# Hybrid decoder layer on eight cores: the core's own input rows are loaded and scaled earlier or later in two instruction orders

### What is the reference?

```python
proj = x @ w_in                                  # q k v | indexer qi ki wi | gate_b gate_c h
q, k, qi, ki = rope(q), rope(k), rope(qi), rope(ki)
score = sum_h wi[h] * relu(qi[h] @ ki.T / 8)     # causal; the 256 best keys of each query are kept
attn = softmax(q @ k.T / 8 over the kept keys) @ v
conv = gate_b * causal_dwconv3(gate_c * h)
mixed = concat(rms_norm(attn), rms_norm(conv)) * gains
x1 = layer_norm(alpha * x + mixed @ w_out)       # alpha * x: the term that the change moves
out = layer_norm(alpha * x1 + (silu(x1 @ w_gate) * (x1 @ w_up)) @ w_down)
```

### What was edited?

SyncE issues `x_mine` no longer ahead of b's chunks but behind a new wait for the end of b's products, and the chunks wo4, wo5, c0 and c1, then conv_x and the rest, stand behind it in the same queue. ScalarE waits for it and scales it right after it has copied b out, ahead of the high parts of wo4 and wo5 (`highs(AT["c", 0])`) and of q, and no longer between the copy of v7 and the convolution copies.

```diff
-            for c in range(AT["q", 2], AT["b", 0]):
+            for c in range(AT["q", 2], AT["wo", 4]):
                 load(c)
+            sp.wait_ge(proj_ready, UNIT["b"] + 1)
             sp.dma_start(x_mine[:], x_rows).then_inc(mine_loaded, 16)
-            for c in range(AT["b", 0], AT["c", 2]):
+            for c in range(AT["wo", 4], AT["c", 2]):
                 load(c)
             sp.wait_ge(proj_ready, UNIT["v3"] + 1)
             sp.dma_start(conv_x[:].rearrange("p k s -> p (k s)"), conv_in).then_inc(conv_x_loaded, 16)
...
             copy_out("b")
+            act.wait_ge(mine_loaded, 16)
+            act.activation(x_mine[:], x_mine[:], ACT.Copy, scale=ALPHA).then_inc(mine_scaled, 1)
             highs(AT["c", 0])
             turned_high("q")
...
             copy_out("v6")
             copy_out("v7")
-            act.wait_ge(mine_loaded, 16)
-            act.activation(x_mine[:], x_mine[:], ACT.Copy, scale=ALPHA).then_inc(mine_scaled, 1)
             conv_copy(0)
             conv_copy(1)
             exponentials(0)
```

### Where does the old version spend its time?

One profiled execution on the slowest core, in us unless ns is written; L12 is line 12 of the kernel. 1 busy time (PEld: TensorE's weight loads), 2 busy tenths in 40 slices (PEclk: granted clock), 3 DMA queues, 4 the chain that ended last, 5 costly groups with the idle time before them and its releaser, 6 DMA issues.

```text
span 306.7 us, 4420 instructions; the slowest of 8 cores (304.0 to 306.7 us)
## 1 busy us (share of the span) xinstructions
PE 292.1 (95%) x1632; PEld 249.0 (81%) x1632; DVE 242.1 (79%) x365; ACT 174.5 (57%) x253; POOL 105.1 (34%) x89
## 2 busy tenths in 40 slices
PE   8789999999999999999999999999999999999990
PEld 8568997758888888888998998988888888888880
DVE  0667794799999999999945556758998888988946
ACT  3466745764555241732148667468788777777710
POOL 1053029995089963600139928730000000000001
PEclk9999999999999999999999999999999999999997
DMA  6999926005930216930097479985999999999301
GB/s 162 283 316 301 224 89 205 3 3 173 309 135 2 77 60 171 314 135 2 3 315 232 128 209 343 318 300 191 296 323 322 339 323 341 326 309 323 137 0 68
DMA packets 17749, 62.21 MB, mean 203 GB/s; under 512 B 2240, under 2 KB 2496, under 8 KB 17728
## 3 DMA queue, kind: packets, MB, share of 16 engines
q1 hardware_dynamic: 17728, 61.93, 63.8%
HBM read 61.40 MB, written 0.52 MB: 202 GB/s over the span
## 4 chain that ended last, share of the span: by engine, by line
PE 82%; DVE 5%; DMA 4%; POOL 3%; issue 3%; ACT 2%; DVEq 0%; POOLq 0%; ACTq 0%
PE banks L626 27%; PE banks L577 11%; PE banks L579 11%; PE banks L578 11%; PE banks L680 5%; PE banks L772 4%; DMA raw_b<-wstream 2%; PE banks L762 2%; DMA raw<-wstream 2%; PE banks L623 2%; DVE scores L1248 1%; PE banks L651 1%; PE banks L637 1%; PE banks L696 1%; PE banks L700 1%
## 5 line engine op out<-in xcount | busy, mean ns | idle before, releaser
L626 PE MATMUL banks<-w_hi,x_hi 128*128 128x512 f32 x144 | 57.3, 399 | 3.2 <-DVE x_lo L450 1.7
L626 PE MATMUL banks<-w_hi,x_lo 128*128 128x512 f32 x144 | 57.4, 399 | 0.0
L443 ACT ACTIVATE w_hi<-raw 128x1024 fp32r<-128x1024 f32 (+2 forms) x55 | 54.3, 1028 | 5.0 <-PE banks L626 2.1
L626 PE MATMUL banks<-w_lo,x_hi 128*128 128x512 f32 x144 | 56.7, 394 | 0.0
L452 DVE TENSOR_TENSOR w_lo<-raw,w_hi 128x1024 fp32r<-128x1024 f32 (+2 forms) x40 | 47.5, 1223 | 4.2 <-ACT w_hi L443 3.9
L452 POOL TENSOR_TENSOR w_lo<-raw,w_hi 128x1024 fp32r<-128x1024 f32 x15 | 36.7, 2476 | 14.5 <-ACT w_hi L443 12.7
L1261 DVE TENSOR_SCALAR_CACHE_REDUCE mask<-scores,small 128x1024 bf16<-128x1024 f32 x31 | 39.6, 1279 | 1.0
L1128 POOL TENSOR_TENSOR small<-small 128x1 f32<-128x1 f32 x4 | 3.6, 907 | 105.2 <-DVE small L1357 99.5
L577 PE MATMUL banks<-w_hi,x_hi 128*128 128x512 f32 x88 | 35.6, 405 | 0.7 <-DVE x_lo L1381 0.7
L626 PEld LDWEIGHTS banks<-w_hi,x_hi 128*128 128x128 f32 x144 | 27.1, 188 | 10.8 <-DVE x_lo L450 2.3
L579 PE MATMUL banks<-w_hi,x_lo 128*128 128x512 f32 x88 | 34.6, 393 | 0.0
(11 more groups left out here) (173 smaller groups left out, 592.4 us busy)
## 6 DMA issues: line engine op xcount, KB each, us to landing
raw<-wstream SPq DMA_DIRECT2D x61, 512.0 KB, 9.0
raw_b<-wstream SPq DMA_DIRECT2D x21, 512.0 KB, 9.7
raw_s<-wstream SPq DMA_DIRECT2D x16, 512.0 KB, 9.7
raw_b<-xs SPq DMA_DIRECT2D x5, 512.0 KB, 7.9
raw<-wqi SPq DMA_DIRECT2D x4, 520.0 KB, 9.8
raw_s<-xs SPq DMA_DIRECT2D x2, 512.0 KB, 10.3
gains<-norms SPq DMA_DIRECT2D x2, 512.0 KB, 15.9
conv_x<-conv_in SPq DMA_DIRECT2D x1, 520.0 KB, 8.1
```

Source lines behind the costliest of these rows:

```text
L443: act.activation(high, whole, ACT.Copy).then_inc(w_high, 1)
L626: mm = pe.matmul(dst, row, part, start=first, stop=last)
```

### How long did it take before?

| what | value |
|---|---|
| time | 307.88 us (307.59 to 308.18) |
| the profiled execution | 308.47 us; span of its slowest core 306.7 us |
| spans of the eight cores | 304.0 to 306.7 us |
| busy: TensorE, VectorE, ScalarE, GpSimd | 95%, 79%, 57%, 34% |
| share of TensorE in the chain that ended last | 82% |
| `x_mine`: issued, time to landing | 72.6 us, 10.9 us |
| `x_mine`: scaled by ScalarE | 142.2 us, in 1.07 us |
| `x_mine`: first read by VectorE (`add_conv`) | 192.3 us |
| mean of one high part of a 128x1024 chunk on ScalarE | 1.03 us |
| issue of conv_x, and of the first convolution chunks c0, c1 | 117.7, 115.0 and 117.3 us |
| landing of wo4, wo5 (4.2 and 4.4 us after issues 103.2, 105.6) | 107.4, 110.0 us |

### Faster or slower?

The kernel now needs 1.5% more time.

The changed kernel takes 313.00 us (median of 11 runs), against 308.11 us (median of 10) for the kernel before on the same chip. The ratio is 1.0149, with a 95% interval of 1.0121 to 1.0177: 4.6 us slower, between 3.7 and 5.5 us. The profiled execution took 312.37 us.

What follows compares the result with a forecast made beforehand. TensorE's gapless chain was taken to bound the kernel, so only its waits count: 307.9 us plus a 4.1 us wait before v7 gave 312.0 us. The stated prediction was 311.8 us, range 309.2 to 314.4.

Steps and rivals of the forecast that it cites:

- The path: In front of v7: v5's copy, behind wo5's high part, ends at 140.1 against 136.0 due, so TensorE waits 4.1 us.
- No gain from the scaling's old place: Ahead of the convolution copies: removing the 1.07 us scaling gains nothing, since ScalarE idled 5.54 us before the first.
- The landing of wo5: In the ten-load burst issued from 124.0: wo5 lands at about 135.4, sized by the burst issued from 69.6.
- one wait of 4.1 us: TensorE in front of v7: waits from 136.0 to 140.1, and all behind it moves along.
- a granted clock that falls after the wait: TensorE after its wait before v7: a falling clock would add to the forecast time; no size given.
- VectorE's search for the keys: VectorE waits for q's high parts by about as much as TensorE's 4.1 us, hidden behind the convolution.
- the convolution's weights: Loads for the convolution: issued up to 9 us later, they should still arrive in time.

### Why the prediction came out right, and where its sum was off

**The main cause.** The change makes the load queue wait for the end of b before it issues x_mine, and the weight chunks wo4 and wo5 stand behind it. They used to be there when ScalarE wanted them; now the second of them, wo5, lands 6 to 10 us after b, depending on the core. ScalarE, which works in order, makes their high parts before it copies v5 out of its bank, and v7 needs that bank. TensorE, which had no gap here, waited 2.8 us for that copy on the slowest core. Three runs show it: with the new load order alone, and the scaling in its old place, the kernel took 312.69 us (ratio 1.0163, 1.0097 to 1.0230), as slow as the full change; with wo4 and wo5 issued ahead of the wait, 308.46 us (1.0016, 0.9992 to 1.0040); with the new load order kept but v5 copied out ahead of the late chunks, 308.49 us (1.0005, 0.9979 to 1.0032). The kernel before took 307.85 us on that chip.

**The path was foretold as it came.** The forecast was that v5's copy, behind wo5's high part, would make TensorE wait 4.1 us in front of v7, and that the time would grow by about as much (311.8 us, range 309.2 to 314.4). Measured were 313.00 us, inside that range, and 4.6 us more than before (3.7 to 5.5), through this very copy.

**No gain from the scaling's old place: right.** The forecast gave nothing for taking the scaling away from in front of the convolution copies. With the scaling alone moved, the kernel took 307.95 us (ratio 0.9997, 0.9961 to 1.0032). ScalarE had sat idle 5.54 us in front of the convolution copies, so 1.07 us more or less there does not count.

**The landing of wo5: forecast a little too late, and not the same on all cores.** The landing was sized by an earlier burst of loads of the kernel before, which put wo5 at 11.4 us after b. On the slowest core its high part began 10.1 us after b, on that core's neighbour 6.4 us. The forecast gave every core one wait of 4.1 us. In the profile four cores waited 1.6 to 3.0 us and four not at all, but the slowest core sets the time.

**The sum: two terms were mis-sized and nearly cancelled, which is luck.** The wait was 4.1 us in the forecast and 2.8 to 3.0 us measured on the three slowest cores. For a granted clock that falls after the wait the forecast had nothing in its sum, naming it only as something that could add. On core 2, v7 was due 12.0 us after the end of b (123.01), at 135.0, and began at 137.94: 2.9 us (3.0 by the profile's list of waits). It then took 7.38 us where it takes 5.57 us in the kernel before (24 x 15.31/66): 1.8 us. Together 4.7 us. On core 6 the same two terms are 2.75 and 0.29 us, 3.0 us together; there the clock kept its level. That core was the slowest of the profiled execution since its b ended late as well, at 124.8 us, against 124.0 us on the slowest core of before: 3.0 + 0.8 = 3.8 of the 3.9 us between the two spans. A b that ends so late needs no change of the load order: with only the scaling moved, one core's b ended at 125.7 us. From the start of the convolution on nothing differs: 14.32 us for it before and after, and 163.3 us from its start to the end of the span (306.7 - 143.39 before, 310.6 - 147.29 after).

**What was said to be hidden or in time: right.** The forecast let VectorE's search for the keys, held up by q's late high parts, hide behind the convolution, and had the convolution's weights still arrive. The unchanged 163.3 us show both. The first convolution chunk was issued 10.3 us later than before, counted from the end of b, a little more than the 9 us forecast, and landed at 136.5 us, well ahead of 147.29, where the convolution starts.

### What carries over to other kernels?

A wait put into an in-order load queue delays every load behind it, not only the one it is meant for: list what stands behind it, and who consumes that. On the consuming engine ask the same again, since here a buffer release stood behind two late chunks and held back an engine that had no gap. If such a wait is wanted, issue what is needed soon ahead of it, or let the engine do its buffer releases first. Here the one brought the kernel back to 308.46 us and the other to 308.49 us, with at most 1.2 and 1.0 us above before by their intervals. The first left less room: one core in its profile still waited 0.7 us.

### What did the runs show of the hardware?

**Neighbouring cores split the loss.** In each of the pairs (0,1), (2,3), (4,5), (6,7) of the profile, one core stayed at 304.0 to 304.8 us and the other took 307.6 to 310.6 us. With the load order alone changed the pairs were 304.5/308.2, 309.5/304.4, 303.9/309.2 and 304.1/310.0 us. It is not always so: in one run of the changed kernel without a profile both cores of a pair took 308.6 us. In both profiles the core whose b ended later on its own time was the one that lost (122.1 against 124.8 us on cores 7 and 6). The later b is itself 0.9 to 2.7 us of the 3.0 to 6.4 us between the two spans of a pair of the changed kernel; the rest is the wait and what the clock cost. There the first load took 5.0 to 5.5 us on the cores that lost and 3.4 to 3.8 us on their neighbours. This would fit two cores drawing on one memory, the later burst running into the earlier; but each core's times count from its own start, so which burst came first is not shown. The Trainium skill, "HBM Reference", section "Specifications (TRN2)", states that the two cores of a pair share the bandwidth of one HBM domain; the pattern of the traces is in keeping with that, but no run here put the bursts of a pair apart, so what exactly is shared stays open.

**A short wait can cost the clock as well, but does not always.** TensorE waited 3.0 us on core 2 and 2.8 us on core 4; then the granted clock stood at 0.50, the 1.2 GHz level, for some 3 us, and v7 took 7.38 and 7.21 us. On core 6 it also waited 2.8 us, the clock stayed at 1.00, and v7 took 5.86 us. (Without a wait it takes 5.57 us.) With the load order alone changed, a core that waited 1.8 us fell to the lower level (v7 7.39 us) and one that waited 2.5 us did not (5.82 us). So in these waits the length alone did not decide it, and where the clock fell v7 took 1.4 to 1.6 us longer than where it kept its level. The Trainium skill, "TensorE: Matmul & The Clock Gate", section "Part 1: The HAM clock gate", lists two states of this clock gate, 1.2 and 2.4 GHz; the stretches in the lower state agree, with 0.50 and nothing between where the whole stretch was in one state.
